# Norms by column block, operand halves from two engines, the dt product inside the mixer, and outputs scaled per token

### Which function is being tuned?

```python
for i in range(DEPTH):                                   # DEPTH = 2
    mp, ms = ada_mod(c_ctx, mod_w[i], mod_b[i]), ada_mod(c, mod_w[i], mod_b[i])
    hp = modulate(rms_norm(xp, norm_mix[i]), mp[0], mp[1])   # h * (1 + scale) + shift
    ...
    # i == 0: neighbourhood attention; i == 1: bidirectional SSD mixer, proj = h @ w_in gives z, x, B, C and dt
    xp = xp + mp[2] * op
    hp = modulate(rms_norm(xp, norm_mlp[i]), mp[3], mp[4])
    xp = xp + mp[5] * (jnp.square(jax.nn.relu(hp @ mlp_w1[i])) @ mlp_w2[i])
    ...                                                  # the same for the latent tokens, xs with ms
y_prompt, y_sample = rms_norm(xp, final_norm), rms_norm(xs, final_norm)
```

### Which lines change?

- `SQ`'s squares of the first three quarters are made and summed into two tiles earlier, during the last two groups of the phase before a norm (`squares` at `j == 2`, `sum_squares`). The last group's residual, squares and sums go block by block behind its four banks (`finish_block`, `square`), and PE sums 6 tiles in place of 16.
- The operand is made in halves of two tiles. DVE multiplies `X` by the reciprocal root (`times_r`); ACT applies scale and shift per tile and token group (`norm` on ACT) and makes the high part. For the first quarter ACT writes the high part directly and DVE makes the value itself (`value`). DVE subtracts the low part (`low`). PE's first chunks read operands by halves (`halves`), in the order of rows and not of blocks.
- After a norm the first two chunks (the first one at A) are split before the norm into spare buffers `sp_hi`, `sp_lo`.
- `dt` is no phase of its own: its 128 columns are the second group of the mixer; the dt arithmetic and the scan begin one group later (`DT0`, `SCAN0`).
- At the end `X` times the gain is transposed and copied to `y_tok` before the last norm is known, three quarters of it beside the last group; PE sums the squares with tokens on the partitions, so that the reciprocal root is one number per token row, and DVE and ACT scale the rows. SP stores the result in six transfers.
- The table of the square root is loaded behind the last exponential of the attention and not in the norm.

```diff
-MIX = [("B", 0), ("C", 0), ("x", 0), ("x", 1), ("x", 2), ("B", 1), ...
+MIX = [("B", 0), ("dt", 0), ("C", 0), ("x", 0), ("x", 1), ("x", 2), ("B", 1), ...
-SCAN0 = 4
+SCAN0 = 5
+DT0 = 2
+AFTER_NORM = ("up0_0", "mix", "up1_0")
+INTO_NORM = ("wo", "down0_3", "wout", "down1_3")
...
+        if p.name in AFTER_NORM and rep == 0 and j < 2:
+            at = 2 + j
+        else:
+            at, turn = turn, 1 - turn
...
+                        if j == 2 and p.name in INTO_NORM and rep >= 2:
+                            act.wait_ge(group_out, p.G0 + rep)
+                            squares(range(2) if rep == 2 else range(2, 3))
...
+                    if norm_next(p, rep) and nxt is not None and early(ph[k + 1]) == 2:
+                        split(l_T(ph[k + 1], 0, 1))
...
+            def norm(layer, shift, p):
+
                 norm_root()
+                k = norms[0] - 2
                 for t in range(4):
+                    if t >= early(p):
+                        split(l_T(p, 0, t))
+                    for u in range(2):
+                        act.wait_ge(xr_ready, 4 + 5 * k + (u + 1 if t == 0 else t + 2))
+                        tiles = slice(4 * t + 2 * u, 4 * t + 2 * u + 2)
+                        for j in range(4 * t + 2 * u, 4 * t + 2 * u + 2):
+                            for r in range(2):
+                                c = slice(r * SEQ, (r + 1) * SEQ)
+                                to = HL[:, j, c] if t == 0 else SQ[:, j, c]
+                                i = nc.scalar.activation(to, SQ[:, j, c], ACT.Identity, scale=modA[:, j, r:r + 1],
+                                                         bias=modv[:, layer, shift + j, r:r + 1])
+                        if t:
+                            link(i)
+                            i = nc.scalar.activation(HL[:, tiles, 0:TOK], SQ[:, tiles, :], ACT.Copy)
+                        i.then_inc(oper_hi, 1)
...
+                def finish_block(rep, b):
+
+                    dve.wait_ge(bank_free, 4 * (p.G0 + rep + 1) + b + 1)
+                    if p.name == "wout":
+                        link(nc.vector.tensor_tensor(U[:, b, :], U[:, b, :], rbc[:, :], ALU.mult))
+                    residual(rep, b).then_inc(res_step if b < 3 else group_out, 1)
+
+                def sum_squares(rep):
+
+                    dve.wait_ge(sq_ready, 4 + 7 * INTO_NORM.index(p.name) + rep)
+                    i = nc.vector.tensor_tensor(SQ[:, 0:4, :], SQ[:, 0:4, :], SQ[:, 4 * rep - 4:4 * rep, :], ALU.add)
+                    link(i)
+                    if rep == 3:
+                        nc.vector.tensor_tensor(SQ[:, 0:2, :], SQ[:, 0:2, :], SQ[:, 2:4, :], ALU.add).then_inc(sq_sum, 1)
...
+                times_r(0, 2)
+                times_r(2, 2)
+                value(0)
+                low(0, 0)
+                times_r(4, 4)
+                value(1)
+                low(0, 1)
+                if early(p) == 1:
+                    split(l_T(p, 0, 1))
+                low(1, 0)
+                times_r(8, 4)
+                low(1, 1)
+                split(l_T(p, 0, 2))
...
+            def norm():
+
+                k = norms[0]
                 norms[0] += 1
+                pe.wait_ge(sq_sum, k + 1)
+                for j in (0, 1, 12, 13, 14, 15):
+                    if j >= 12:
+                        pe.wait_ge(sq_ready, 4 + 7 * k + 3 + j - 11)
+                    i = nc.tensor.matmul(STAT[:, 0:TOK], ones, SQ[:, j, :], start=j == 0, stop=j == 15)
...
+            def beside_last(s, q):
+
+                if s == 3 and q == 1:
+                    for j in range(3):
+                        y_turn(j)
+                if s == 3 and q == 2:
+                    y_turn(3)
+                if s == 3 and q == 3:
+                    y_turn(4)
+                    y_turn(5)
```

More of the change, by code:

```diff
@@ L163, in by_block @@
         ls = p.l_at(rep)
-        return c == ls[-1] or (c == ls[0] and len(ls) == len(p.groups[rep])) or p.width < CH_N
+        first = c == ls[0] and len(ls) == len(p.groups[rep]) and (rep or p.name not in AFTER_NORM)
+        return c == ls[-1] or first or p.wid(rep) < CH_N
     def read_count(T, u):
         return 4 * nth[T] + 4 if by_block(*where[T]) else 4 * nth[T] + 2 * (u + 1)
+    place_of, last_in, turn = [], [], 0
+    seen = {}
+    for T in l_chunks:
+        p, rep, c = where[T]
+        j = p.l_at(rep).index(c)
+        if p.name in AFTER_NORM and rep == 0 and j < 2:
+            at = 2 + j
+        else:
+            at, turn = turn, 1 - turn
+        place_of.append(at)
+        last_in.append(seen.get(at))
+        seen[at] = T
     def rows_done(p, rep):
@@ L890, in phase @@
                             beside(rep, j - 1)
+                        if j == 3 and p.name in INTO_NORM and rep >= 2:
+                            sum_squares(rep)
+                            if p.name == "down1_3":
+                                for t in (range(2) if rep == 2 else range(2, 3)):
+                                    times_gain(t)
                     nxt = split_ahead(k, rep)
@@ new lines, in last_norm @@
+            def last_norm():
+                pe.wait_ge(sq_sum, 4)
+                for j in (0, 1, 12, 13, 14, 15):
+                    if j >= 12:
+                        pe.wait_ge(sq_ready, 4 + 7 * 3 + 3 + j - 11)
+                    for r in range(2):
+                        i = nc.tensor.matmul(STAT[:, r:r + 1], SQ[:, j, r * SEQ:(r + 1) * SEQ], one[:, 0:1],
+                                             start=j == 0 and r == 0, stop=j == 15, skip_group_check=True)
+                    if j == 15:
+                        i.then_inc(stat_ready, 1)
+                    if j >= 12:
+                        b = j - 12
+                        pe.wait_ge(xg_a, b + 1)
+                        if b % 2 == 0:
+                            pe.wait_ge(bank_free, 4 * G_END["down1_3"] + b // 2 + 1)
+                        i = turn_tile(bank[b // 2], j)
+                        if b % 2:
+                            i.then_inc(f_t, 1)
```

381 lines of the change are left out of this document (227 added, 154 removed).

### What did one profiled run look like?

One profiled execution on the slowest core, in us unless ns is written; L12 is line 12 of the kernel. 1 busy time (PEld: TensorE's weight loads), 2 busy tenths in 40 slices (PEclk: granted clock), 3 DMA queues, 4 the chain that ended last, 5 costly groups with the idle time before them and its releaser, 6 DMA issues.

```text
span 2951.9 us, 41453 instructions
## 1 busy us (share of the span) xinstructions
PE 2858.4 (97%) x17103; PEld 2328.5 (79%) x17103; DVE 1784.2 (60%) x2611; ACT 1379.7 (47%) x2057; POOL 74.0 (3%) x87
## 2 busy tenths in 40 slices
PE   6999999899999999999799999999989999999997
PEld 4767787677777777778688888888878888888886
DVE  3667464654454455456667877777566666566665
ACT  3555353333333333334357777786434444444443
POOL 0000000000000000000000011111000000000000
PEclk9999999999999999999799999999999999999999
DMA  8997858688888888886357776765545565665652
GB/s 322 360 330 259 304 188 295 233 300 312 303 303 307 309 303 302 309 305 225 104 187 225 231 230 201 238 202 175 193 129 177 194 186 186 194 191 186 188 192 77
DMA packets 378731, 697.71 MB, mean 236 GB/s; under 512 B 12160, under 2 KB 55584, under 8 KB 377520
## 3 DMA queue, kind: packets, MB, share of 16 engines
q1 hardware_dynamic: 373568, 676.38, 68.0%
q0 software_dynamic: 4368, 16.46, 1.7%
q10 hardware_dynamic: 608, 2.23, 0.2%
HBM read 686.50 MB, written 8.52 MB: 235 GB/s over the span
## 4 chain that ended last, share of the span: by engine, by line
PE 48%; DVE 2%; ACT 0%; issue 0%; POOL 0%; ACTq 0%; POOLq 0%; DVEq 0%
PE bank L1269 30%; PE bank L1268 7%; PE bank L1271 7%; PE bank L1520 1%; PE bank L1538 0%; PE bank L1535 0%; DVE w_lo L827 0%; DVE SQ L954 0%; PE bank L1495 0%; PE bank L1510 0%; PE bank L1340 0%; DVE HL L941 0%; DVE SQ L959 0%; DVE SQ L948 0%; DVE SQ L946 0%
## 5 line engine op out<-in xcount | busy, mean ns | idle before, releaser
L827 DVE TENSOR_TENSOR w_lo<-raw,w_hi 128x1024 fp32r<-128x1024 f32 x872 | 1036.2, 1220 | 905.4 <-ACT w_hi L502 905.0
L1269 PE MATMUL bank<-HL,w_hi 128*128 128x512 f32 x4368 | 1435.5, 403 | 50.9 <-DVE HL L941 41.1
L502 ACT ACTIVATE w_hi<-raw 128x1024 fp32r<-128x1024 f32 x872 | 883.0, 1048 | 965.9 <-PE bank L1269 512.8
L1269 PE MATMUL bank<-HID,w_hi 128*128 128x512 f32 x2560 | 827.1, 399 | 0.1
L1269 PEld LDWEIGHTS bank<-HL,w_hi 128*128 128x128 f32 x4368 | 687.1, 190 | 149.4 <-issue 95.0
L1268 PE MATMUL bank<-HL,w_lo 128*128 128x256 f32 x2184 | 612.0, 280 | 0.0
L1271 PE MATMUL bank<-HL,w_lo 128*128 128x256 f32 x2184 | 610.6, 280 | 0.0
L1268 PEld LDWEIGHTS bank<-HL,w_lo 128*128 128x128 f32 x2184 | 414.1, 190 | 101.0
L1271 PEld LDWEIGHTS bank<-HL,w_lo 128*128 128x128 f32 x2184 | 415.3, 190 | 86.9
L1269 PEld LDWEIGHTS bank<-HID,w_hi 128*128 128x128 f32 x2560 | 396.8, 189 | 54.6 <-issue 53.3
L1268 PE MATMUL bank<-HID,w_lo 128*128 128x256 f32 x1280 | 356.4, 278 | 0.0
(11 more groups left out here) (208 smaller groups left out, 1318.8 us busy)
## 6 DMA issues: line engine op xcount, KB each, us to landing
raw<-in_mlp_w SPq DMA_DIRECT2D x256, 1024.0 KB, 6.1
raw<-in_mod_w SPq DMA_DIRECT2D x192, 1024.0 KB, 5.2
raw<-in_ssm_w_in SPq DMA_DIRECT2D x80, 1024.0 KB, 5.2
raw<-in_na_wqkv SPq DMA_DIRECT2D x48, 1024.0 KB, 7.3
raw<-in_ssm_w_out SPq DMA_DIRECT2D x32, 1024.0 KB, 5.0
raw<-in_na_wo SPq DMA_DIRECT2D x16, 1024.0 KB, 7.4
bc_prompt<-ac_scratch SPq DMA_DIRECT2D x16, 512.0 KB, 7.8
bc_sample<-ac_scratch SPq DMA_DIRECT2D x16, 512.0 KB, 8.2
```

What stands on the lines that cost most here:

```text
L502: nc.scalar.activation(w_hi[:, k % 2, u * n:(u + 1) * n], raw[:, T % RAW_SLOTS, u * n:(u + 1) * n], ACT.Copy).then_inc(hi_ready, 1)
L827: nc.vector.tensor_tensor(w_lo[:, k % 2, s], raw[:, T % RAW_SLOTS, s], w_hi[:, k % 2, s], ALU.subtract).then_inc(lo_ready, 1)
L1269: i = nc.tensor.matmul(bank[b][:, :], hi, a, start=first, stop=last)
```

### How fast was the old version?

| | |
|---|---|
| median of 3 runs | 2956.62 us (2955.4 to 2957.81) |
| the profiled execution | 2953.85 us, its span 2951.9 us |
| TensorE | busy 97% of the span, mean granted clock 0.985 |
| VectorE, ScalarE | busy 60% and 47% |
| bytes moved by DMA | 697.71 MB, 235 GB/s over the span |

### Did it help?

The edit saved 1.8% of the run time.

The changed kernel takes 2904.16 us (median of 4 runs, 2903.63 to 2905.14) against 2957.14 for the kernel before (4 runs, 2955.4 to 2957.81): a ratio of 0.9822, 95% interval 0.9805 to 0.9839. 2904.6 was forecast. Its profiled span is 2901.8 us, 50.1 shorter.

What follows compares the result with a forecast made beforehand. PE, busy 97% of the span, bounds the kernel, so only its idle or slow stretches give time back: 7.0 + 17.1 + 12.8 + 15.1 = 52.0 off 2953.85 gives 2901.85, as median 2904.6; bounds 2894 to 2926, own range 2896 to 2914.

Steps and rivals of the forecast that it cites:

- A: Norm at T = 553.19, up to the end of the first group behind it: 46.2 us before, 7.0 to be won.
- D: Kernel's tail, last product (T = 2922.39) to end of span: 29.5 us before, 15.1 to be won.
- T: At each place, the end of PE's last product of the phase before, from which times are counted.
- C: Norm at 2183.30, from a last product to the next group's: 47.4 us before, 12.8 to be won.
- R: End of the last residual before a norm's restart: T + 3.7 at A, 2.65 at B, 3.3 at C.
- B: Norm ahead of the mixer, T = 1432.47, with dt and first mixer group: 63.3 us before, 17.1 to be won.
- The balance: First group behind a norm: last low part 19.1 us behind the restart, PE ready for it at 18.75, nearly equal.
- Rival 1: Behind a norm ACT becomes the bound, a quarter taking 7.6 and not 6.3: 12 us more, 2917; chance 0.13.
- rivals 4 and 5: First groups at lower clock: 4, through half of each, 2917, chance 0.04; 5, through the whole, 2963, chance 0.03.
- Rival 3: At B, dt gives half back through convolution, split before evacuation and late scan: 8.5 us more, 2913; chance 0.08.
- Rival 2: At the end, stores run one behind the other on SP's queue: 5.5 us more, 2910; chance 0.10.
- At nothing: Parts priced at no cost: early squares and sums, pre-splits (else B and C lose 2.4 each), root's table, later scan.

### Why was the prediction right?

**What bounds.** Only the four places moved; each stretch between them differs by at most 0.3 us, the transposes ahead of D set apart.

**The restart.** Forecast at T + 10.3, 9.25 and 9.9, measured 9.82, 8.73 and 9.33. Half a microsecond each is the residuals: a block takes 1.0, not 1.1 (1.46 at C, not 1.64), so R is T + 3.0, 1.9 and 2.5; the chain behind R is 6.81 at all three, forecast 6.6. At two places the forecast's own terms give less than it took: at B they add to T - 2.2 for DVE, not T - 2.0, and at C to R = T + 3.0, not 3.3. DVE at B, where its last split ends at T - 2.2:

```profile
1425.45 0.42 DVE L1030 TENSOR_TENSOR U<-bank,U 128x256 f32<-128x256 f32 x1
...
1426.44 0.42 DVE L1030 TENSOR_TENSOR U<-bank,U 128x256 f32<-128x256 f32 x1
...
1429.08 0.61 DVE L975 SCALAR_TENSOR_TENSOR X<-U,modv,X 128x128 f32<-128x128 f32 x2
1431.44 1.75 DVE L1075 RECIPROCAL rbc<-rbc 128x256 f32<-128x256 f32 x1 [1.74 <-ACT rbc L640]
...
1435.71 0.69 DVE L1094 TENSOR_TENSOR HL<-U,HL 128x512 fp32r<-128x512 f32 x1 [0.15 <-ACT HL L657]
...
1454.74 0.69 DVE L1094 TENSOR_TENSOR HL<-SQ,HL 128x512 fp32r<-128x512 f32 x1 [1.51 <-ACT HL L661]
```

**The first group** took 29.5, 25.1 and 24.9 us (28.9, 24.7 and 24.7 forecast). The balance was nearly so: the last low part (the row of 1454.74) ends 18.9 behind the restart at B, and PE comes to it at 19.5, as it loses 2.7 to the lower clock in 5.4 us, not 2. I had ACT a little ahead of PE as the bound, with a wait of 0.3 to 1 us on the last low part; it was PE, with no such wait at B and C, and with the clock held up it is ACT. One price in ACT's sum was wrong: its 128x512 copies took 0.63 each, not 0.3 (0.54 from start to start). As a split cost it 1.9 and not 2.1, a quarter still took 6.3, the top of the forecast's 6.0 to 6.3. Rival 1 fell, as eight pieces took 3.19, 0.40 each; rivals 4 and 5 fell, as behind the 5.4 us at 0.50 the window from 1441.9 to 1450.0 (shown above) has 0.97. At A a load that lands late sets the fourth part, as forecast, and the group took 0.6 longer than that. ACT there:

```profile
581.47 2.01 ACT L550 ACTIVATE w_hi<-raw 128x1024 fp32r<-128x1024 f32 x2 [2.81 <-DMA raw<-in_mlp_w]
```

**dt**: 11.95 against 12.25, with 3.48 on the split (3.7 forecast), 1.10 on the evacuation (1.6 to 2 forecast) and 1.4 for the lower clock in the fourth chunk (1.0). The evacuation is shorter because the split ahead of it was done by then. Rival 3's knock-on was in the forecast already.

**The end** is the term that was off: 5.44 to the first store, forecast 4.0. I had let the sums follow the last square at once, but of the six `y_turn` that the change puts beside the last group two stand behind its last product: PE's queue has eight transposes before them and six more among them; with all sums first it was 4.11. Two smaller errors (7.52 for 8.0, 2.07 for 2.4) gave 0.8 of the 1.4 back. Rival 2 fell with the stores' overlap: 7.52 from the first issue is less than the 12.2 that the forecast had for a sequence. (The forecast's 4000 us for the loads one by one is nearer 3900, as 676.38 MB are 645 loads of 1024 KB; the argument stays.)

**At nothing**: no wait stood for the early squares, and the second pre-split is worth 1.9 at its two places, with 1.1 more at B hidden by the clock.

**Luck.** The mechanism held at each place, but the closeness of the total is in part luck. Restarts 0.5 early and first groups 0.2 to 0.6 late cancel, and so do the errors at the end. The profiled execution took 2903.63, 1.8 more than the 2901.85 forecast for it; the median came out within 0.5 because it lies 0.5 above the profiled one, and not 2.8 as before.

**The share of each part**, as far as undone one by one: early sums 9.6, the operand 9.1 (of which waiting by halves alone gives 7.85), place of dt 5.4 (2.6 of it by the halves again), second pre-split 1.9, the table 0.7. The end, 14.5, is read as a stage and was not taken apart. That leaves 11 to 14 of the 52 (the first pre-split and the residuals block by block among them) to parts that weren't undone.

### What carries over to other kernels?

Cost a stage from the end of the work before it to the end of the work behind it, and follow each engine's queue: a forecast by adding up rows held to within 0.6 us at each of four places. Where a chain ends on PE, look at what else its queue holds at that moment: transposes that were ready cost 1.3 us ahead of sums that were waited for. Where two engines nearly tie, speeding up one alone (the clock here) gives little; the other must follow. And read from an edit's code what else it moves: two of the edits here did more than they were named for.

### What did the runs show of the hardware?

The granted clock can differ at the same place of the same work. Behind B's restart and the same idle time of 5.60 us it was 0.50 or 0.51 over the first 5.4 us in four kernels (the changed one among them) and 0.65 to 0.72 in three. Where the group behind dt begins, behind PE's waits of 3.5 and 1.1 us, it was 1.00 over the first 5.5 us in seven of the kernels with dt second (the changed one among them) and 0.53 to 0.72 in four of the others, with a fifth (0.63) where the wait was one of 5.9. The changed kernel there (columns as in the earlier trace rows):

```profile
1473.50:1479.00 5.50, 5.45 (x32) 4.81 (x33) 4.71 (x7) 3.41 (x6) 0.00 (x0) 1.00 0.91 317
```

From there to C's sums the first seven took 687.8 us (688.8 with one pre-split, whose edit also moves DVE's work there) and the five 689.2 to 690.5. The kernel with two stores, whose code differs only at the end, was one of the five. A chance difference of 1.4 to 2.7 us at one place is more than some of these edits are worth, and only stages tell them apart.

Sums of 128x1 took 2.80 us for 24 instructions, 0.117 each: as dear per instruction as the transposes (1.95 for 16, 0.122).
